# Two NSA or DSA jobs' values in one bank, 64-row score products, and high-part products first

**Trace summary.** How to read it: one execution, slowest core, us unless ns; L and a number is a source line. 1 busy time by engine, 2 the same in 40 slices (tenths; PEclk the granted TensorE clock), 3 DMA queues, 4 the chain that set the end, 5 groups by cost and what they waited for, 6 DMA issues and landing times.

```text
span 2302.3 us, 42527 instructions
## 1 busy us (share of the span) xinstructions
PE 2291.3 (100%) x16196; PEld 2097.2 (91%) x16196; DVE 1833.3 (80%) x2988; ACT 1140.9 (50%) x1509; POOL 4.8 (0%) x10
## 2 busy tenths in 40 slices
PE   9999999999999999999999999999999999999999
PEld 8998999999998999999999888999999998889998
DVE  8778468788878558887978888787798788878877
ACT  5345465445445465444444675653354447655433
POOL 0000000000000000000000000000000000000000
PEclk9999999999999999999999999999999999999999
DMA  7555445555655435554556433455555554334653
GB/s 256 185 182 209 156 141 192 188 191 166 202 182 200 163 138 189 195 191 155 201 191 203 173 139 114 165 192 189 185 174 191 191 176 169 127 121 166 217 189 130
DMA packets 76816, 407.63 MB, mean 177 GB/s; under 512 B 9264, under 2 KB 9920, under 8 KB 44336
## 3 DMA queue, kind: packets, MB, share of 16 engines
q1 hardware_dynamic: 75792, 404.93, 51.6%
q10 hardware_dynamic: 720, 0.89, 0.1%
q0 software_dynamic: 208, 0.49, 0.1%
HBM read 405.23 MB, written 1.05 MB: 176 GB/s over the span
## 4 chain that ended last, share of the span: by engine, by line
PE 95%; DVE 3%; issue 1%; ACT 1%; DMA 0%; DVEq 0%; SPq 0%; ACTq 0%
PE ps_aux L581 14%; PE ps_proj L615 13%; PE ps_y L221 10%; PE ps_y L223 10%; PE ps_y L222 10%; PE ps_aux L586 7%; PE ps_proj L619 7%; PE ps_proj L221 5%; PE ps_proj L223 5%; PE ps_proj L222 5%; PE ps_y L1763 1%; PE ps_proj L581 1%; PE ps_aux L1796 1%; PE ps_y L1774 1%; DVE w_lo_front L114 1%
## 5 line engine op out<-in xcount | busy, mean ns | idle before, releaser
L114 DVE TENSOR_TENSOR w_lo_front<-w_raw_front,w_hi_front 128x2048 fp32r<-128x2048 f32 x242 | 553.3, 2286 | 59.1 <-ACT w_hi_front L89 58.7
L89 ACT CAST w_hi_front<-w_raw_front 128x2048 fp32r<-128x2048 f32 x242 | 461.0, 1905 | 185.0 <-PE ps_aux L581 153.1
L581 PE MATMUL ps_aux<-xt_lo_hi,w_hi_front 128*128 128x512 f32 x1386 | 501.1, 393 | 0.0
L223 PE MATMUL ps_y<-hidden_hi,w_hi_back 128*128 128x256 f32 x1344 | 378.6, 282 | 0.0
L221 PE MATMUL ps_y<-hidden_lo,w_hi_back 128*128 128x256 f32 x1344 | 378.6, 282 | 0.0
L222 PE MATMUL ps_y<-hidden_hi,w_lo_back 128*128 128x256 f32 x1344 | 377.4, 281 | 0.0
L586 PE MATMUL ps_aux<-xt_lo_hi,w_lo_front 128*128 128x256 f32 x1386 | 363.7, 281 | 0.0
L89 ACT CAST w_hi_back<-w_raw_back 128x1024 fp32r<-128x1024 f32 x252 | 264.6, 1050 | 188.9 <-PE ps_y L223 144.3
L799 ACT ACTIVATE silu_gate<-silu_gate 128x256 f32<-128x256 f32 x176 | 73.6, 418 | 511.1 <-DVE silu_gate L836 511.1
L615 PE MATMUL ps_proj<-xt_lo_hi,w_hi_front 128*128 128x512 f32 x1280 | 323.6, 395 | 0.0
L114 DVE TENSOR_TENSOR w_lo_back<-w_raw_back,w_hi_back 128x1024 fp32r<-128x1024 f32 x252 | 307.0, 1218 | 4.8 <-ACT w_hi_back L89 4.4
(11 more groups left out here) (423 smaller groups left out, 3924.7 us busy)
## 6 DMA issues: line engine op xcount, KB each, us to landing
w_raw_front<-in_stream SPq DMA_DIRECT2D x251, 1024.0 KB, 4.9
w_raw_back<-in_stream SPq DMA_DIRECT2D x252, 512.0 KB, 3.8
m_rel_bias<-in_rel_bias SPq DMA_DIRECT2D x2, 2048.0 KB, 8.5
m_params<-in_params SPq DMA_DIRECT2D x2, 656.0 KB, 4.3
w_raw_front<-in_stream SPq DMA_DIRECT2D x4, 256.0 KB, 6.6
w_raw_front<-in_stream SPq DMA_DIRECT2D x2, 512.0 KB, 8.3
x<-in_x ACTq DMA_DIRECT2D x3, 256.0 KB, 6.7
out<-x SPq DMA_DIRECT2D x3, 256.0 KB, 2.2
```

The source lines that it names most:

```text
L89: self.nc.scalar.copy(self.hi[part][:, parity], self.raw[part][:, parity]).then_inc(self.hi_done[part], 1)
L114: eng.tensor_tensor(self.lo[part][:, parity], self.raw[part][:, parity], self.hi[part][:, parity].bitcast(F32), ALU.subtract).then_inc(sel ...
L223: return nc.tensor.matmul(out, ah, bh, start=False, stop=stop)
L581: return nc.tensor.matmul(bank[:], hi[:, cols], s.xlh[:, k].rearrange("p j t -> p (j t)"), start=k == 0, stop=k == KD - 1)
```

**Timings so far.**

- median of 3 runs: 2304.36 us (2304.11 to 2306.08)
- profiled execution: time / span: 2304.13 / 2302.3 us
- TensorE busy, share of the span: 2291.3 us, 100%
- VectorE busy: 1833.3 us, 80%
- ScalarE busy: 1140.9 us, 50%
- share of TensorE in the chain that ended last: 95%
- granted TensorE clock: 1.00
- first layer's loop, 1378 to 1450 us (72 us): TensorE / VectorE / ScalarE busy: 72.00 / 56.58 / 44.05 us
- a low part (L114): front 128x2048 / back 128x1024, mean: 2286 / 1218 ns

**Computes.**

```python
def hybrid_mixer(h, w_in, w_gate, ...):
    ... = jnp.split(h @ w_in, offs, axis=-1)
    o_a = stick_breaking_attention(...)   # 4 heads
    o_b = nsa_attention(...)              # 8 heads in 2 groups: compressed, selected and window branch, each with a gate
    o_c = dsa_attention(...)              # 4 heads, one key and value head, keys chosen by an index
    # o_a, o_b, o_c go through w_br_a, w_br_b, w_br_c; the three results are weighted by
    # sigmoids of the three parts of h @ w_gate, added, and multiplied by w_out
```

**Patch.**

- Values of jobs 2k and 2k+1 are made one after the other at the end of one step, the first branch's and the second's of a group into the same region of a bank, the two DSA tiles side by side. All pairs but the last use `pa[0]`, the last uses `pa[1]`.
- Turned probabilities have one bank, `py[2]`. Scores of jobs with i = 1 are two products over 64 rows each, one for each head, into `py[0]` and `py[1]` or `py[3]` and `pa[1]`; with i = 0 they stay one product.
- `project` (both mixers' gates and other projections) makes all products with the high part of the weights first, and waits for the low part only then. Between the two it can do other work: the queries' turning in gate 3, the compressed probabilities' in step 2, the last job's in step 20.
- Low parts of the gates' weights are made one step later in the loop, and from the larger mixer's slot 12 on back buffers are loaded ahead of front ones.
- The loop has 21 steps on TensorE where it had 23.

```diff
+
+    def load_back_first(self, sp, first, count):
+
+        with sp.Fori(0, count // 2) as i:
+            for k in range(2):
+                self.load(sp, 1, first + 2 * i + k, k)
+                self.load(sp, 0, first + 2 * i + k + 1, 1 - k)
+
+    def load_mix2(self, sp, first):
+
+        self.load_slots(sp, first, LOOP_SLOT)
+        self.load_back_first(sp, first + LOOP_SLOT, MIX2_SLOTS - LOOP_SLOT)
 
...
@@ -1013,17 +1026,28 @@
     return m
 
 
-def project(s, w, base, slot0, q, out, xn=None):
-
-    hi, lo = w.chunk(s.nc.tensor, base, slot0 + q // 3, q % 3)
+def project(s, w, base, slot0, q, out, xn=None, between=None):
+
+    nc, pe = s.nc, s.nc.tensor
+    slot, c = slot0 + q // 3, q % 3
+    hi, lo = w.parts(slot, c)
+    if c != 1:
+        pe.wait_ge(w.hi_done[c // 2], base + slot + 1)
     for k in range(KD):
         if xn is not None and k % 2 == 0:
             mark, layer = xn
-            mark.need(s.nc.tensor, layer, "xn_ready", k // 2 + 1)
-        cols = slice(k * P, (k + 1) * P)
-        last = product(s.nc, out, (hi[:, cols], lo[:, cols]), (s.nh[:, k], s.nl[:, k]),
-                       k == 0, k == KD - 1)
-    w.taken(last, q % 3)
+            mark.need(pe, layer, "xn_ready", k // 2 + 1)
+        part = hi[:, k * P:(k + 1) * P]
+        nc.tensor.matmul(out, part, s.nl[:, k], start=k == 0, stop=False)
+        nc.tensor.matmul(out, part, s.nh[:, k], start=False, stop=False)
+    if between is not None:
+        between()
+    if c != 1:
+        pe.wait_ge(w.split[c // 2], base + slot + 3)
+    for k in range(KD):
+        last = nc.tensor.matmul(out, lo[:, k * P:(k + 1) * P], s.nh[:, k], start=False,
+                                stop=k == KD - 1)
+    w.taken(last, c)
 
 
 def wide_part(s, w, base, slot0, q0, j, banks, xh, xl, n=None):
...
 
-LAST_JOB = {g: max(j for j in range(len(JOBS)) if job_group(j) == g) for g in range(len(GROUPS))}
+VALUES_AT = {(job | 1) + 2 if job < len(JOBS) - 2 else len(JOBS): job for job in range(0, len(JOBS), 2)}
+LAST_STEP = len(JOBS)
+
+
+def score_bank(s, job, e):
+
+    pair = ((s.py[0], s.py[1]), (s.py[3], s.pa[1]))[job % 2]
+    return pair[0][:, e * P:(e + 1) * P] if JOBS[job][1] == 0 else pair[e][:, 0:T]
+
+
+def out_bank(s, job):
+
+    return s.pa[job // (len(JOBS) - 2)]
 
 GATE_AT = dict(zip(list(range(18)) + [19, 20], range(4, GATES)))
-TURN_LAG, PV_LAG = 2, 3
+TURN_LAG = 2
 MERGE2_CASTS = {0: (1, 18), 1: (0, 19), 3: (1, 19), 4: (0, 20), 5: (1, 20), 6: (0, 21), 7: (1, 21)}
 MERGE2_LOWS = {2: ((1, 18),), 3: ((0, 19),), 6: ((1, 19), (0, 20))}
 MERGED_LOWS = {1: 0, 2: 1, 5: 2, 7: 3}
-PCT_AT = 3
+PCT_AT = 2
 SORTED = 2
-BACK_AT = {0: 10, **{step + 1: P2_GATE[g] // 3 + 1 for step, g in GATE_AT.items()
+BACK_AT = {1: 10, **{step + 2: P2_GATE[g] // 3 + 1 for step, g in GATE_AT.items()
                      if P2_GATE[g] % 3 == 2}}
 FRONT_AT = {step + 1: slot + 1 for step, slot in BACK_AT.items()}
 
...
@@ -1728,19 +1764,22 @@
                     s.py[b][:, (j - 2 * b) * T + i * P:(j - 2 * b) * T + (i + 1) * P],
                     m.zn[:, i, at:at + P], s.ident[:])
         mark.inc(last, "kT_done")
-    gate(3)
-    need("q_turned", 1)
...
+        need("q_turned", 1)
+        for c3, bank in enumerate((3, 0, 1)):
+            if bank == 3:
+                need("relu_ready", 8)
+            else:
+                need("kT_ready", bank + 1)
+            for cc in range(2):
+                c = 2 * c3 + cc
+                for i in range(TT):
+                    last = nc.tensor.transpose(s.py[bank][:, cc * T + i * P:cc * T + (i + 1) * P],
+                                               m.zn[:, i, c * P:(c + 1) * P], s.ident[:])
+            mark.inc(last, "qT_done")
+
+    gate(3, turn_queries)
     need("kcT_ready", 1)
     need("vbd_ready", 1)
     need("qT_ready", 2)
...
@@ -1753,61 +1792,76 @@
     mark.inc(last, "cs_done")
     need("kT_ready", 3)
     need("qT_ready", 3)
-    for step in range(len(JOBS) + PV_LAG):
+
+    def turn(job):
+        i = JOBS[job][1]
+        need("probs_ready", job + 1)
+        if job >= 1:
+            need("probsT_ready", job)
+        for e in range(2):
+            for kc in range(i + 1):
+                j = e * (i + 1) + kc
+                last = nc.tensor.transpose(s.py[2][:, j * P:(j + 1) * P],
+                                           m.scs[job % 3][:, j * P:(j + 1) * P], s.ident[:])
+        mark.inc(last, "probsT_done")
+
+    def turn_last():
+        turn(len(JOBS) - 1)
+
+    def turn_compressed():
+        need("cp_ready", 1)
+        for i in range(TT):
+            last = nc.tensor.transpose(s.pa[0][:, i * P:(i + 1) * P],
+                                       m.cs[:, i].rearrange("p h c -> p (h c)"), s.ident[:])
+        mark.inc(last, "pcT_done")
+
+    def values(job0):
+        pair = job0 // 2
+        if pair == 0:
+            need("cs_ready", 1)
+            need("pcT_ready", 1)
+        else:
+            need("o_ready", pair)
+        for job in (job0, job0 + 1):
+            p, i, br = JOBS[job]
+            out = out_bank(s, job0)[:, (job % 2 if br == 3 else 0) * P:][:, 0:P]
+            need("probsT_ready", job + 1)
+            for e in range(2):
+                for kc in range(i + 1):
+                    v = {1: m.zi[:, kc, ZI_NVS + p // 2 * DH:][:, 0:DH],
+                         2: m.zn[:, kc, ZN_NVW + p // 2 * DH:][:, 0:DH],
+                         3: m.zn[:, kc, ZN_DV:ZN_DV + DH]}[br]
+                    last = nc.tensor.matmul(out[e * DH:(e + 1) * DH], v,
+                                            m.pT[:, job % 2, e * (i + 1) + kc],
+                                            start=br != 2 and kc == 0, stop=kc == i and br == 3)
+            if br == 2:
+                last = nc.tensor.matmul(
+                    out, m.vbd[:, 2 * p:2 * p + 2].rearrange("p h d -> p (h d)"),
+                    m.pcT[:, i * P:(i + 1) * P], start=False, stop=True)
+            mark.inc(last, "pv_done")
+
+    for step in range(LAST_STEP + 1):
         if step < len(JOBS):
             p, i, br = JOBS[step]
             if step >= 2:
                 need("biased", step - 1)
             kv = {1: p // 2, 2: NSA_GROUPS + p // 2, 3: NKV - 1}[br]
-            qc, kw = p + (NSA_HEADS // 2 if br == 3 else 0), (i + 1) * P
-            mark.inc(nc.tensor.matmul(s.py[step % 2][:, 0:2 * kw], m.qT[:, qc, i * P:(i + 1) * P],
-                                      m.kbd[:, kv, :, 0:kw]), "scores_done")
-        if 0 <= step - TURN_LAG < len(JOBS):
-            job = step - TURN_LAG
-            i, b = JOBS[job][1], job % 2
-            need("probs_ready", job + 1)
-            if job >= 2:
-                need("probsT_ready", job - 1)
-            for e in range(2):
-                for kc in range(i + 1):
-                    j = e * (i + 1) + kc
-                    last = nc.tensor.transpose(s.py[2 + b][:, j * P:(j + 1) * P],
-                                               m.scs[job % 3][:, j * P:(j + 1) * P], s.ident[:])
-            mark.inc(last, "probsT_done")
+            qc = p + (NSA_HEADS // 2 if br == 3 else 0)
+            if i == 0:
+                last = nc.tensor.matmul(s.py[0 if step % 2 == 0 else 3][:, 0:2 * P],
+                                        m.qT[:, qc, 0:P], m.kbd[:, kv, :, 0:P])
+            else:
+                for e in range(2):
+                    rows = slice(e * DH, (e + 1) * DH)
+                    last = nc.tensor.matmul(score_bank(s, step, e), m.qT[rows, qc, P:T],
+                                            m.kbd[rows, kv, e])
+            mark.inc(last, "scores_done")
+        if step >= TURN_LAG:
+            turn(step - TURN_LAG)
         if step in GATE_AT:
-            gate(GATE_AT[step])
-        if step >= PV_LAG:
-            job = step - PV_LAG
-            p, i, br = JOBS[job]
-            g, toks = job_group(job), slice(i * P, (i + 1) * P)
-            out, first = s.pa[g % 2], job == 0 or job_group(job - 1) != g
-            need("probsT_ready", job + 1)
-            if first and g >= 2:
-                need("o_ready", g - 1)
-            if g == 0 and first:
-                need("cs_ready", 1)
-            if g == 1 and first:
-                need("pcT_ready", 1)
-            for e in range(2):
-                for kc in range(i + 1):
-                    v = {1: m.zi[:, kc, ZI_NVS + p // 2 * DH:][:, 0:DH],
-                         2: m.zn[:, kc, ZN_NVW + p // 2 * DH:][:, 0:DH],
-                         3: m.zn[:, kc, ZN_DV:ZN_DV + DH]}[br]
-                    last = nc.tensor.matmul(out[e * DH:(e + 1) * DH, 0:P], v,
-                                            m.pT[:, job % 2, e * (i + 1) + kc],
-                                            start=br != 2 and kc == 0, stop=kc == i and br == 3)
-            if br == 2:
-                need("pcT_ready", 1)
-                last = nc.tensor.matmul(
-                    out[:, 0:P], m.vbd[:, 2 * p:2 * p + 2].rearrange("p h d -> p (h d)"),
```

(84 more changed lines are left out.)

**Effect.** The kernel needs nearly the same time, 0.45% less.

| | before | changed |
|---|---|---|
| median, us | 2304.36 (2304.11 to 2306.08, 5 runs) | 2294.09 (2293.89 to 2294.53, 5 runs) |
| ratio | | 0.9955, 95% interval 0.9944 to 0.9965 |
| span of the profiled execution, us | 2302.3 | 2292.7 |
| granted TensorE clock | 1.00 | 1.00 |

The account below looks back on a forecast made before the run. TensorE was taken to bound the larger mixer's loop, busy all 72.0 us of the steady stretch against VectorE's 56.6 us. Terms 7 + 1.5 + 2 + 1.5 = 12 us gave 2292.5 us, range 2287.5 to 2298.5.

Parts of the forecast that it names:

- Values of two jobs together: Larger mixer's loop: merging values saves 0.35 us for each of 10 pairs in 2 layers, 7 us.
- 64-row halves: Larger mixer's scores: 0.63 against 0.86 us, about 0.15 us taken back by changes of tile; twenty jobs, 1.5 us.
- The first term: Merged values, larger mixer's loop: one change of tile of about 0.2 us goes per pair of jobs.
- The second: Merged values, larger mixer's loop: two value groups run together should save another 0.15 us.
- entry and exit: Larger mixer's 64-row scores: changes of tile going in and out take back about 0.15 us of 0.23 us.
- The loop's start: Larger mixer's loop: low parts split later and queries turned inside the gate give 2 us back from TensorE's waits.
- The last job's turning inside the last gate: End of the larger mixer's loop: turning the last job's probabilities inside the last gate gives 1.5 us.
- High-part products first: Projections: high-part products first are the same products, so no term.
- the scenario for a slower kernel: Two loops: 12 front low parts each hold TensorE 1.3 us, 16 us come back, 2308 us; slower given 0.04.
- the four terms: Larger mixer's loop: merged values 7, scores 1.5, loop's start 2, last job's turning 1.5 us; sum 12 us.

**Why the prediction was right in time and where its steps missed.**

The kernel became 10.3 us faster, where 12 us were forecast. The main cause is that TensorE, which bounds the larger mixer's attention loop, spends less time there between gate projections, and that part of the prediction held. Up to the first product behind the loop 4.8 us a layer were won: 2.4 us in the steady stretch of 12 jobs, where four jobs fell from 18.44 to 17.61 us, about 1.0 us at the start and 1.4 us at the end. In the steady stretch the values of two jobs made together give 0.66 us of those 0.83 us, and the 64-row scores 0.17 us.

The parts lean on one another. Put back alone, the NSA values apart cost 3.0 us, one score product 1.25 us, nothing inside the gates 1.0 us, low parts made a step earlier 4.9 us, and every projection waiting for its low part first 11.6 us. That is more than the whole gain, so none of these is a share of it.

**Values of two jobs together, forecast 0.35 us a pair and 7 us in all: right in mechanism, a little large.** It was added up from 0.2 us for a change of tile and 0.15 us for joining two value groups. With scores as one product of 512 columns on both sides, four jobs take 18.44 us with values apart and 17.78 us with values together: 0.33 us a pair. Beside the 64-row halves it is less: with only the NSA values made apart again, four jobs take 18.13 us against 17.61 us, 0.26 us a pair, and the kernel takes 2297.10 us, 3.0 us more. The first term held: in the chain of waits, full scores behind a half-width value product took 1.06 or 0.63 us (two tiles of keys or one), behind a full-width one 0.86 or 0.43 us. The chain goes by ends; by starts this 0.20 us stands about half on the scores (0.96 against 0.86 us) and half on the gate ahead of the value group (3.02 against 2.93 us). The second was a little large: joining two groups of four passes saves 2 x 0.37 - 0.59 = 0.15 us, but joining two of eight saves 2 x 0.59 - 1.07 = 0.11 us. The Trainium skill's page "TensorEngine Tiling (Array Packing)", section "Key Properties", says that changing the tiling mode drains the engine; the 0.20 us that a change of tile cost here agrees.

**64-row halves, forecast 0.08 us a job net and 1.5 us in all: right.** Two halves take 0.63 us where one product takes 0.86 us, but in the chain the transposes behind them take 0.37 us and not 0.22 us; by starts about half of this lies ahead of them, where the gate takes 3.01 us in place of 2.93 us. The forecast of about 0.15 us for entry and exit held. Four jobs with two of them fell by 0.17 us, and with one product again the kernel took 2295.34 us, 1.25 us more. Most of what the halves save is paid back on the changes of tile. The halves go to separate banks; the same page says in "Gotcha 1: PSUM Pressure" that row tiles cannot use one bank at once, which no run here tests.

**The loop's start, forecast 2 us for the queries' turning inside the gate and the later low parts together: the size was right, one of the two reasons was not.** 0.96 us a layer were won up to job 4. With the queries turned behind the gate again, TensorE waits 0.5 us for them and begins the loop 0.71 us later, and job 4 starts no later at all: VectorE bounds these first steps. Whether the queries are turned inside their gate or behind it, TensorE pauses in the fourth gate of the loop until the first front low part is done, 85.0 us after the layer's first scores, so its earlier arrival is only a longer wait. With the low parts made a step earlier again, job 4's scores start 1.23 us later, although the loop begins at the same time. The order on VectorE is what counted: the first probabilities no longer stand behind a low part of 1.22 us, nor the next ones behind one of 2.29 us.

**The last job's turning inside the last gate, forecast 1.5 us: 1.1 us.** Taken out of the gate it cost 0.53 us a layer; the mechanism was right and the size too large.

**High-part products first, "the same products: no term": this step failed.** It is right that the order alone makes no product shorter, and the smaller mixer gained nothing: from its first to its last 64-row score product it is 587.2 us before and after. But the low parts are now made a step later, and four of the six front ones in a layer's loop are ready only after their gate has begun. The first is ready 2.2 us after its gate's first product, and even the new order does not hide all of that: the 16 high-part products take 1.9 us, and TensorE pauses for 0.39 us where products follow each other by 0.12 us. When every projection waited for its low part first, the kernel took 2305.69 us, 11.6 us more and as slow as the kernel before (ratio 1.0006, 0.9997 to 1.0016). I had counted just this danger in the scenario for a slower kernel, 1.3 us at each of 12 front low parts and so 16 us, without seeing that the product order is what takes it away. In the kernel before, TensorE's list of waits had no low part in it, and the first front one was done 1.8 us ahead of its gate. So there the order had next to nothing to give; it is the condition for the later low parts and what rests on them. No run was made with the low parts as early as before and also waited for first, so this last step is argued and not shown.

**Not forecast: a new wait at the loop's end.** Job 15's values used to stand between two score products in the one step that has no gate. With them moved ahead, TensorE reached the turning of job 17 with VectorE still masking job 18's scores, and waits 0.6 us a layer. With the two swapped on VectorE in that step, the wait is gone and the kernel takes 2292.64 us, 1.45 us less. This is close in size to the distance between the 12 us forecast and the 10.3 us measured.

The parts do not add up to the last tenth. In the loop's end three pairs at 0.33 us, two half pairs at 0.08 us and the last turning at 0.53 us, less 0.67 us for the start that the new wait delays, come to 1.0 us of the 1.4 us measured. The other 0.4 us a layer was not separated. Over the whole kernel, the four terms put at what they measured (20 pairs at 0.33 us, 1.25 us, 1.9 us, 1.1 us) less 1.45 us for the new wait give about 9.4 us, against 10.3 us measured. That 12 us came so close is therefore in part luck: a wait that was not foreseen was partly offset by a gain that has no term either. Two parts of the change were not undone by themselves, the loading of back buffers ahead of front ones and the single bank for turned probabilities, and what they give or cost stays open.

**What to carry to other kernels.**

Where TensorE is the bound, count changes of tile: put half-width and 64-row products next to one another, since each trip out of full width and back cost 0.15 to 0.2 us here, and a 64-row split beside merged values was worth only 0.08 us a job. Moving work of TensorE forward pays only where TensorE bounds; at the loop's start the same 0.5 us wait vanished with no gain, while reordering VectorE paid. When work is moved out from between two dependent steps, look at what the other engine does in that gap and in which order, and before work is delayed on one engine, find what will hide it on the other.

**What the runs showed of the hardware that was not expected.**

Two 64-row halves took 0.63 us to the start of the next product both behind full-width products and directly behind half-width value products, where a full-width score product took 0.2 us longer behind the latter. Going into the halves was not free, though: by starts the gate ahead of them took 3.01 us against 2.93 us ahead of a full-width product, and the compressed branch's product of the values 0.42 us against 0.33 us. A group of eight value passes took 0.59 us to the next start both ahead of halves and ahead of a full-width product, so no run here separates the price of going from one kind of tile to the other from the price of leaving the first. Further value passes in the same kind of tile were cheap and even: four more took 0.22 us (0.59 us less 0.37 us), eight more 0.48 us (1.07 us less 0.59 us), 0.055 to 0.06 us a pass.
